# Delta-net heads: output projection moved one head later, decay matrices by running sums on VectorE

### Which function is being tuned?

```python
def _gated_delta_rule_chunked(q, k, v, g, beta):
    ...
    g = jnp.cumsum(g, axis=-1)
    ...
    decay = jnp.exp(jnp.where(lower, g[..., :, None] - g[..., None, :], -jnp.inf))
    k_beta = k * beta[..., None]
    a = jnp.where(strict, jnp.einsum('nbhcd,nbhsd->nbhcs', k_beta, k) * decay, 0.0)
    t_inv = lax.linalg.triangular_solve(a + eye, jnp.broadcast_to(eye, a.shape),
                                        left_side=True, lower=True, unit_diagonal=True)
    u = jnp.einsum('nbhcs,nbhsd->nbhcd', t_inv, v * beta[..., None])
    w = jnp.einsum('nbhcs,nbhsd->nbhcd', t_inv, k_beta * jnp.exp(g)[..., None])
    qk = jnp.einsum('nbhcd,nbhsd->nbhcs', q, k) * decay
    # then a scan over the chunks carries the state
def _gated_deltanet_mixer(x, w_in, conv_w, a_log, dt_bias, norm_w, w_out):
    h = x @ w_in                       # q, k, v, z, beta, a
    # short convolution and silu of q, k, v; both directions summed into o
    o = _rmsnorm_f32(o, norm_w) * jax.nn.silu(z.astype(jnp.float32).reshape(bsz, seqlen, DN_NV, DN_DV))
    return o.reshape(bsz, seqlen, DN_V_DIM).astype(x.dtype) @ w_out
```

### What was edited?

The output projection of head i is done in the body of head i + 1: in its tail for the middle heads, as filler of the inversion in the last. The first body is peeled off the loop and has none. The last head's z moves from the inversion to the recurrence. The decay matrices are made from rows of log decays that are turned once, written to DRAM, spread over all partitions by a load for each head, run through VectorE's masked scan (one for each head and direction), added in pairs by GpSimd and exponentiated by ScalarE. The product of masks and log decays on GpSimd and the four matmuls go. The first head's rows are loaded by GpSimd's queue; two masks of 128 x 512 are loaded ahead of the first weights.

```diff
-PREPARE = [("D0", 2), ("tr0", 4), ("tr1", 5), ("tr2", 6), ("tr3", 7), ("D1", 3)]
-TURN_O = [("oT0", 0), ("oT1", 1)]
+PREPARE = [("tr0", 4), ("tr1", 5), ("tr2", 6), ("tr3", 7)]
+TURN_O = [("oT0", 6), ("oT1", 7)]
+OUTPUT = [(f"y{n}", n % 2) for n in range(8)]
...
# SyncE
+            for d in range(2):
+                mask = dram["const"][:, (C_SB, C_SF)[d]:(C_SB, C_SF)[d] + P].rearrange("p (a n) -> p a n", a=1).to_broadcast([P, TT, P])
+                sp.dma_start(later[:, d].rearrange("p (t n) -> p t n", t=TT), mask).then_inc(later_in, 16)
+            def load_spans(n):
+                sp.wait_ge(dec_ready, n * 2)
+                for d in range(2):
+                    sp.dma_start(by_head[:, :, d], t["gate_rows"][d * NV:(d + 1) * NV][at].partition_broadcast(P)).then_inc(spans_in, 16)
...
# TensorE
-                decay(0)
                 for ct in range(4):
                     (transposes of q, k, v)
-                between()
-                decay(1)
...
-                if with_next:
-                    pe.wait_ge(z_in, (i + 1) * 16)
+                pe.wait_ge(z_in, (i + 1) * 16)
...
-                    if with_next:
-                        make_z(step)
+                    make_z(step)
...
                 if with_next:
-                    prepare(uses, i, i + 1, turn_o)
+                    prepare(uses, i, i + 1)
+                    for n in range(8):
+                        if uses is MAIN:
+                            for h in range(2):
+                                project_out(uses, "y", i, i - 1, n, h)
+                        if n == 3:
+                            turn_kq(uses, i, i + 1)
+                        if n == 5:
+                            scores(uses, i, i + 1)
+                    turn_o()
...
# GpSimd
-                for h in range(2):
-                    for d in range(2):
-                        log_decay = raw[:, :, d, h:h + 1].to_broadcast([P, TT, P])
-                        nc.gpsimd.tensor_tensor(triG[:, 2 * h + d], tri[d]..., log_decay, ALU.mult).then_inc(triG_ready, 1)
+                for h in range(2):
+                    pool.wait_ge(span_ready, n * 4 + 2 * h + 2)
+                    nc.gpsimd.tensor_tensor(spans[:, 2 * h], spans[:, 2 * h], spans[:, 2 * h + 1], ALU.add).then_inc(decay_ready, 1)
...
# VectorE
+            def span(n, h, d):
+                row, mask = spans[:, 2 * h + d], later[:, d]
+                if d:
+                    row, mask = backwards(row), backwards(mask)
+                nc.vector.tensor_tensor_scan(row, row, mask, 0.0, ALU.add, ALU.mult).then_inc(span_ready, 1)
...
+                if ct == 2:
+                    for n in range(4):
+                        span(0, n // 2, n % 2)
...
+                    for n, slot in enumerate((4, 9, 10, 15)):
+                        jobs.setdefault(slot, []).append(lambda n=n: span(i + 1, n // 2, n % 2))
+                else:
+                    for n, slot in enumerate((0, 1, 3, 5, 7, 10, 14, 18)):
+                        jobs[slot] = [lambda n=n: add_output("y", n)]
...
                 if with_next:
                     normalise(uses, i, i + 1)
                 for n in range(8):
+                    if uses is MAIN:
+                        add_output("y", n)
                     if with_next and n == 5:
                         mask_scores(uses, i, i + 1)
```

More of the change, by code:

```diff
@@ L115, with dn_uses @@
 PROJECT = [("proj0", 0), ("proj1", 1), ("proj2", 0), ("proj3", 1)]
-PREPARE = [("D0", 2), ("tr0", 4), ("tr1", 5), ("tr2", 6), ("tr3", 7), ("D1", 3)]
-TURN_O = [("oT0", 0), ("oT1", 1)]
+PREPARE = [("tr0", 4), ("tr1", 5), ("tr2", 6), ("tr3", 7)]
+TURN_O = [("oT0", 6), ("oT1", 7)]
+OUTPUT = [(f"y{n}", n % 2) for n in range(8)]
 PREPARE_LATE = [("kT", 2), ("qT", 3), ("KK", 2), ("KQ", 3)]
-def dn_uses(with_next):
+def dn_uses(with_next, with_last):
     names = [("taps", 2)] if with_next else []
@@ L125, in dn_uses @@
         names += PROJECT
+    else:
+        names += OUTPUT
     names += [(f"B{m}", 4 + m % 2) for m in range(7)] + [("G0", 6), ("G1", 7), ("G2", 2), ("G3", 3)]
@@ L137, in dn_uses, with backwards, head_zero @@
     if with_next:
-        names += PREPARE
-    names += TURN_O + [(f"y{n}", n % 2) for n in range(8)]
-    if with_next:
-        names += PREPARE_LATE
+        names += PREPARE + OUTPUT * with_last + PREPARE_LATE + TURN_O
+    else:
+        names += TURN_O + [(f"end{n}", n % 2) for n in range(8)]
     return Uses(names)
+def backwards(row):
+    (step, count), = row.ap[1:]
+    return bass.AP(row.tensor, row.offset + step * (count - 1), [list(row.ap[0]), [-step, count]])
+def head_zero(n):
+    return isinstance(n, int) and n == 0
 def rsqrt(nc, t, pool, out, x, eps, added, count):
@@ L156, in delta_net @@
     FIRST_HEAD = Uses(PREPARE + PREPARE_LATE)
-    MAIN, LAST = dn_uses(True), dn_uses(False)
+    FIRST, MAIN, LAST = dn_uses(True, False), dn_uses(True, True), dn_uses(False, True)
     c, ps, res, xT = t["const"], t["ps"], t["res"], t["xT"]
@@ L172, in delta_net @@
         conv = ring[1][:, 0:2048].rearrange("p (c n) -> p c n", c=4)
-        triG = ring[1][:, 2048:4096].rearrange("p (c t n) -> p c t n", c=4, t=TT)
-        th, kq_sq = (ring[2][:, at:at + 1024].rearrange("p (c n) -> p c n", c=2) for at in (0, 1024))
+        spans = ring[1][:, 2048:4096].rearrange("p (c n) -> p c n", c=4)
+        th, later = (ring[2][:, at:at + 1024].rearrange("p (c n) -> p c n", c=2) for at in (0, 1024))
         dec, kqm = (ring[2][:, at:at + 1024].rearrange("p (c t n) -> p c t n", c=2, t=TT) for at in (2048, 3072))
@@ L177, in delta_net @@
         A, X = (t["wd"][:, 1, f].rearrange("p (c t n) -> p c t n", c=2, t=TT) for f in range(2))
+        kq_sq = X.rearrange("p c t n -> p c (t n)")
         wo = t["wd"][:, 2]
@@ L204, in delta_net @@
         gb = sb("gb", [P, 5 * TT, 2, 2])
-        raw = sb("raw", [P, TT, 2, 2])
         nw = sb("nw", [P, 1])
@@ L219, in delta_net @@
         sums_ready = sem("sums_ready")
-        gb_ready, triG_ready, dec_ready, at_ready, qkd_ready = (sem(n) for n in ("gb_ready", "triG_ready", "dec_ready", "at_ready", "qkd_ready"))
+        gb_ready, span_ready, dec_ready, at_ready, qkd_ready = (sem(n) for n in ("gb_ready", "span_ready", "dec_ready", "at_ready", "qkd_ready"))
+        turned_gates, gates_kept, first_spans_in, spans_in, later_in, decay_ready = (sem(n) for n in ("turned_gates", "gates_kept", "first_spans_in", "spans_in", "later_in", "decay_ready"))
         T_ready, U_ready = sem("T_ready"), sem("U_ready")
@@ L225, in delta_net @@
         sq_ready, ss_ready, kq_ready, kqT_ready, v_ready = (sem(n) for n in ("sq_ready", "ss_ready", "kq_ready", "kqT_ready", "v_ready"))
-        mask_ready, head_raw_ready = sem("mask_ready"), sem("head_raw_ready")
+        mask_ready = sem("mask_ready")
         xm_ready, W_ready = sem("xm_ready"), sem("W_ready")
@@ L237, in delta_net @@
         zeros = t["gains"][0:CAP, 1, 1]
-        earlier = {0: 2, 1: 2, 2: 2, 3: 1, 4: 4, 5: 4, 6: 0, 7: 0}
+        earlier = {0: 2, 1: 2, 2: 2, 3: 1, 4: 4, 5: 4, 6: 1, 7: 0}
         base = {b: n + FIRST_HEAD.per.get(b, 0) for b, n in earlier.items()}
@@ L247, in read_of @@
             h = i + 1
-            if name[:-1] in ("D", "tr", "proj", "z", "y", "oT"):
+            if name[:-1] in ("tr", "proj", "z", "y", "oT", "end"):
                 n = int(name[-1])
@@ L251, in read_of @@
                     return (v_ready, h * 2 + n - 1) if n >= 2 else (kq_ready, h * 2 + 2 - n)
-                return {"D": (dec_ready, h * 2 + n + 1), "proj": (conv_ready, h * 4 + n + 1), "z": (zs_ready, i * 2 + n + 1),
-                        "y": (y_ready, 1 + i * 8 + n + 1), "oT": (oT_ready, 1 + i * 2 + n + 1)}[name[:-1]]
+                return {"proj": (conv_ready, h * 4 + n + 1), "z": (zs_ready, i * 2 + n + 1),
+                        "y": (y_ready, 1 + (i - 1) * 8 + n + 1), "end": (y_ready, 1 + i * 8 + n + 1), "oT": (oT_ready, 1 + i * 2 + n + 1)}[name[:-1]]
             if name in ("kT", "qT"):
@@ L276, in last_read @@
             if b < 2:
-                return y_ready, 1 + i * 8
+                return (conv_ready, 4) if head_zero(i) else (y_ready, 1 + (i - 1) * 8)
+            if b >= 6 and head_zero(i):
+                return v_ready, b - 5
             return {2: (at_ready, i * 2 + 2), 3: (mask_ready, i * 2 + 2), 4: (kq_ready, i * 2 + 2), 5: (kq_ready, i * 2 + 1),
-                    6: (v_ready, i * 2 + 1), 7: (v_ready, i * 2 + 2)}[b]
+                    6: (oT_ready, i * 2), 7: (oT_ready, 1 + i * 2)}[b]
         def nth(uses, name, i):
@@ L284, in nth @@
                 return b, earlier[b] + k
-            return b, base[b] + i * MAIN.per[b] + k
+            if uses is FIRST:
+                return b, base[b] + k
+            return b, base[b] + FIRST.per.get(b, 0) + (i - 1) * MAIN.per[b] + k
         def merged(which, h, l, tt=None):
@@ L337, in load_w, with load_z @@
```

(155 more changed lines are left out.)

### What did one profiled run look like?

The page is one execution under the profiler, slowest core; times in us unless marked ns, Lnnn a source line. Parts: engine busy times, 40 slices in busy tenths (PEclk is TensorE's granted clock), DMA queues, the critical chain, the costliest instruction groups (busy, mean ns, idle before and its releaser), DMA issues. The chain is left out here.

```text
span 1734.4 us, 20354 instructions
## 1 busy us (share of the span) xinstructions
PE 1570.4 (91%) x6926; PEld 991.2 (57%) x6926; DVE 860.7 (50%) x1774; ACT 343.9 (20%) x765; POOL 180.6 (10%) x183
## 2 busy tenths in 40 slices
PE   8999999999999999999987799967899997799990
PEld 5576685775866758668675444425555554644440
DVE  3665655656566566565565411117245547411116
ACT  2122121231222312222121011101322221011110
POOL 1201203012030120200101100012000001100003
PEclk9999999999999999999997899988899998699995
DMA  6760101101011111100510699962111143299964
GB/s 203 243 193 25 48 24 48 49 24 48 24 48 36 37 36 37 46 3 11 197 58 3 231 305 352 356 219 81 62 38 37 38 149 119 100 302 354 352 214 154
DMA packets 148740, 212.67 MB, mean 123 GB/s; under 512 B 8552, under 2 KB 120416, under 8 KB 148704
## 3 DMA queue, kind: packets, MB, share of 16 engines
q1 hardware_dynamic: 137600, 172.62, 30.7%
q10 hardware_dynamic: 6496, 22.81, 3.6%
q0 software_dynamic: 4608, 16.78, 2.6%
HBM read 174.96 MB, written 37.22 MB: 122 GB/s over the span
## 5 line engine op out<-in xcount | busy, mean ns | idle before, releaser
L1489 PE MATMUL bank<-wgu,moe_xgT 128*96 128x512 f32 x512 | 225.2, 592 | 3.3 <-DVE moe_xgT L1719 2.2
L419 PE MATMUL bank<-xT,wgu 128*128 128x512 f32 x448 | 210.6, 600 | 0.0
L1489 PEld LDWEIGHTS bank<-wgu,moe_xgT 128*96 128x96 f32 x512 | 80.9, 163 | 123.2 <-issue 123.2
L1719 DVE COPY moe_xgT<-bank 128x384 f32<-128x384 f32 x34 | 18.9, 557 | 209.6 <-PE bank L1477 206.3
L503 PE MATMUL bank<-wd,xT 128*128 128x256 f32 x512 | 117.7, 380 | 0.9 <-DVE res L1125 0.9
L1509 PE MATMUL bank<-wd,moe_hidT 128*96 128x512 f32 x256 | 115.3, 593 | 2.9 <-DVE moe_hidT L1727 2.9
L637 PE MATMUL bank<-wd,oT 128*128 128x512 f32 x256 | 115.4, 600 | 1.0 <-ACT oT L807 1.0
L419 PEld LDWEIGHTS bank<-xT,wgu 128*128 128x128 f32 x448 | 78.1, 191 | 63.7 <-issue 63.6
L503 PEld LDWEIGHTS bank<-wd,xT 128*128 128x128 f32 x512 | 95.7, 190 | 13.9 <-issue 1.7
L930 DVE SCALAR_TENSOR_TENSOR wgu<-bank,taps,wgu 128x510 f32<-128x510 f32 (+1 forms) x128 | 95.2, 744 | 8.6 <-ACT wgu L696 8.1
L1025 DVE TENSOR_TENSOR TU<-TU,bank 128x512 f32<-128x512 f32 x112 | 75.1, 686 | 20.5 <-PE bank L556 12.8
(11 more groups left out here) (307 smaller groups left out, 2471.2 us busy)
## 6 DMA issues: line engine op xcount, KB each, us to landing
wgu<-moe_w_gate SPq DMA_DIRECT2D x32, 1024.0 KB, 10.1
wgu<-moe_w_up SPq DMA_DIRECT2D x32, 1024.0 KB, 12.3
wd<-moe_w_down SPq DMA_DIRECT2D x32, 1024.0 KB, 5.8
wgu<-dn_w_in SPq DMA_DIRECT2D x32, 512.0 KB, 3.8
slots_y<-moe_y_rows ACTq DMA_DIRECT2D x32, 384.0 KB, 6.3
slots_x<-gains SPq DMA_DIRECT2D x1, 9984.0 KB, 39.4
moe_x_rows<-slots_x ACTq DMA_DIRECT2D x26, 384.0 KB, 7.7
wd<-dn_w_in SPq DMA_DIRECT2D x8, 1024.0 KB, 5.2
```

The costliest lines, as they stand in the source:

```text
L419: mm = pe.matmul(bank[:], wqkv[:, ct, k], xT[:, k], start=k == 0, stop=k == KD - 1)
L1489: mm = pe.matmul(ps[2][0:CAP], xgT[:, r, k], wgu[:, r, k].rearrange("p a f -> p (a f)"), start=k == 0, stop=k == KD - 1)
```

### What were the times without the change?

| what | value |
|---|---|
| median of 3 runs | 1743.52 us (1738.69 to 1743.69) |
| profiled execution, its own time | 1736.56 us |
| its span | 1734.4 us |
| TensorE matmul busy | 1570.4 us (91%) |
| VectorE busy | 860.7 us (50%) |
| ScalarE, GpSimd busy | 343.9 us (20%), 180.6 us (10%) |
| granted TensorE clock, mean of the span | 0.954 |
| TensorE's waits before turning outputs (seven of them) | 8.1 us in all |

### Faster or slower?

Change in run time: +3.9%.

| | before | after |
|---|---|---|
| median | 1742.31 us (4 runs) | 1808.99 us (4 runs, 1806.64 to 1811.42) |
| ratio | | 1.039, interval 1.0369 to 1.0411 |
| profiled execution, its span | 1736.56, 1734.4 us | 1806.64, 1804.7 us |
| TensorE matmul busy | 1570.4 us (91%) | 1565.3 us (87%) |
| mean granted TensorE clock | 0.954 | 0.928 |

What follows compares the result with a forecast made beforehand. The prediction took TensorE to bound the kernel in the delta net's eight heads. First head -11, last head +11, prologue +4 and scans +1, with middle heads at 0, gave +5 us: 1748 us, range 1733 to 1763.

Steps and rivals of the forecast that it cites:

- the middle heads: Six middle heads: the projection starts earlier but waits for VectorE's first add, so they keep none of the saving; change 0 us.
- The last head: Last head's recurrence: gate projection as filler makes steps 8.6 us, not 5.3; +12 us, a faster tail returning 1 to 2.
- the first head: First head's tail: it loses its projection and is then bound by the normalisation; -11 us.
- the prologue: Before the first head: two mask loads ahead of the weights and VectorE's four scans push the last convolution; +4 us.
- the scans: Middle of a head: the scans fall into VectorE's gaps and cost 0 to 0.3 us a head; +1 us.

### Why was the prediction wrong, and where it was right?

**What set the measured outcome.** The change made the kernel 67 us slower (1742.3 to 1809.0), and the main cause is a load on the wrong side of two large transfers: the rows of log decays for the second head are loaded behind 13.8 MB of zero fills on SyncE's queue. VectorE waits 39.1 us for them in front of its first scan of the loop, in the first head, and TensorE waits 37.6 us for VectorE. With that load issued ahead of the fills, and nothing else changed, the kernel took 1767.8 us: 41 of the 67 us. The rest lies in the prologue, the middle heads and the last head, for the most part in new waits of TensorE and in a lower clock behind them.

**The step that failed: the first head.** The forecast was that the first head, whose tail has no projection any more, gets 11 us shorter. It got 31 us longer, 142.2 against 111.2 us. The forecast weighed the new transfers in the prologue and the place of the scans on VectorE, but put the new load of rows at nothing and did not follow it through SyncE's order to what stood ahead of it. With the load moved up the head takes 102.3 us, 8.9 less than before. The rest of the way to 11 is clock: as forecast, the tail is bound by the normalisation, and TensorE waits 7.13 us for it, but the 24 passes behind that wait run at 0.50 of the full clock and take 5.7 us in place of 3.0.

**The second step that failed, the middle heads: the wait was right, its price not complete.** With the rows on time the kernel still took 1767.8 us, 20 more than the 1748 forecast. The forecast said that the saving of four matmuls a head (3.8 us) is lost again, since the projection begins early with only two banks of PSUM to write to, and VectorE, whose adds free them, adds only behind its normalisation. TensorE was to idle from 379.9 to 385.0 us, 5.1 us; the trace shows 4.97 us. What was left out is what idling does to the clock: after it the granted clock is 0.53, and the eight passes that follow take 6.77 us in place of 3.6. So these heads took 113.85 us and not 111.2. Two experiments on the kernel with the load moved up (113.57 us a head) show it. With the gap filled by matmuls whose results nobody reads, the clock stays at 1.00, the head takes 111.57 us and the kernel 1753.7, 14 us less; the six heads account for 12 of them, and that is what the clock alone costs. With VectorE's first two adds moved into its own 2.0 us gap, the wait is 1.65 us, the head takes 108.25 us and the kernel 1738.1: most of the wait and the clock together are 30 us. The Trainium skill, "TensorE: Matmul & The Clock Gate", section "HAM oscillation — how this bites in real kernels", tells of the same pattern, a wait in every round that lowers the clock and lets the next round start slow; the traces here agree, with 0.53 behind 4.9 us of idleness and 1.00 behind 1.65 and 0.69 us.

**The last head: direction right, size short.** Its gate projection as filler of the recurrence was to cost 12 us, less 1 to 2 in the tail. The timeline of after has the steps:

```profile
955.52 1.05 PE L637 MATMUL bank<-r,TU 128*128 128x128 f32 x8
...
964.04 1.05 PE L637 MATMUL bank<-r,TU 128*128 128x128 f32 x8
...
972.57 1.05 PE L637 MATMUL bank<-r,TU 128*128 128x128 f32 x8
```

They are 8.5 us apart, against 5.3 before, as forecast. Not forecast was that the projection's weights for the last but one head are asked for only when the adds of the head before it are done, and are needed at once, because there the projection is the inversion's filler: TensorE waits 4.67 us until 902.5 us, and the six passes behind take 4.54 us at a granted clock of 0.63, some 1.8 us more than at 1.00. The last two heads together cost 17.1 us more than before, or 13.2 in the kernel with the load moved up and the first two adds early; the forecast for the two was +11. How the surplus divides was not tried.

**The prologue: +4 forecast, +7.6 measured.** Two mask loads take 2.39 us of SyncE's time ahead of the weights. The four scans take VectorE 5.58 us (one of them took 2.2), and the last convolution begins at 56.45 in place of 50.99 us. Most of the other 2 us is clock again: TensorE waits 7.17 and 4.19 us, and the 24 passes behind run at 0.50 and take 5.7 us, against 3.3 for the same ones before. The scan was sized at 0.7 to 1.4 us from the add of the same shape; it takes 1.22 us (median). The Trainium skill, "DVE: opcode table, instruction layouts, handler registers and perf-mode slots", section "Datapath and trigger behaviour", has the scan at half throughput; 1.22 against 0.69 us for an add of 128x512 fits that. In the middle of a head the scans lie in VectorE's gaps and cost next to nothing, as forecast: the inversion shows no new wait of TensorE.

**What the change is worth by itself.** With the late rows and most of the bank wait out (the load moved up, the first two adds early), a middle head takes 108.25 us in place of 111.19, 2.9 of the 4.7 us that its removed work and wait would suggest; most of the other 1.8 us are the 1.65 us left of the bank wait. Against the kernel before, the prologue costs 7.4 us and the last two heads 13.2, the first head saves 9.1 and the next five 14.7, so that the DeltaNet ends 3.2 us earlier, at 923.5 us. The whole kernel took 1738.1 us, against 1738.7 for the kernel before when it was timed again (median of 13 runs): in the two profiled executions the part behind the DeltaNet, which the change does not touch, took 811.1 against 807.7 us, for a cause that was not looked into. The interval of the ratio, 0.9973 to 1.001, shows no gain. Which share of the last head's loss could be had back was not tried.

One reading of the forecast was off without bearing on its sum: the heads before were put at 109 to 111 us, and the first six take 111.19 each.

### What carries over to other kernels?

Follow every new load through the queue that issues it: what stands ahead of it there counts, and not only when its data exist. Here one line in another place was worth 41 us. Work that leaves TensorE shortens a stage only if what releases its next matmul comes earlier too; where work is moved to the front of a stage with few banks, look where the reader of those banks stands. Price a new wait of TensorE at its length plus the slower matmuls behind it: here waits of 4.7 to 37.6 us were each followed by a stretch at a lower granted clock, worth 1.6 to 3.2 us. Where such a gap can't be closed, work put into it can make it cheaper, as ten passes without use did here.

### What did the runs show of the hardware?

- TensorE's granted clock was 0.53 (in another run's head 0.70) in the 5 to 7 us behind an idle stretch of 4.9 us, 0.50 behind waits of 7.13 us, and stayed at 1.00 behind idle stretches of 1.65 and 0.69 us. Ten extra passes a head in the stretch of 4.9 us made the kernel 14 us faster. A short wait is not always free: behind one of 1.99 us in the prologue of the kernel before, the granted clock was 0.61 to 0.63 for 4.5 us.
- Two loads of 512 KB that land 5.7 us after issue in a later head came 39 us after they were needed behind 13.8 MB of fills, and their own issue took 26.12 us in place of 1.31.
- VectorE's masked scan of 128x512 float32 values took 1.22 us (median of 32; one took 2.2), also where both operands run backwards, against 0.69 us for an add.
